# Block-2 attention reordered: NSA units first, output projection split in two by contraction

## What was changed

All NSA units come first, then the DSA units of query block 0, 3, 2, 1. The eight output jobs of K=8 become sixteen of K=4: `out2n` contracts the NSA features, `out2` the DSA features. One `out2n` job is put on TensorE after the value product in each of the unit positions 39, 40, 42, 43, 45, 46, 48 and 49, always in bank 2. ScalarE rounds the weight tile three places on, in the next position behind the copy and the exponentials; GpSimd splits it in that position behind its unit's scaling; VectorE adds the product to the residual there, an addition that comes eight times more in all. The filler matmul is left out of DSA units. The eight `out2` jobs follow the last unit.

```diff
-    jobs += [(("out2", i), 8, SEQ, "dve") for i in range(KD)]
+    jobs += [(("out2n", i), 4, SEQ, "dve") for i in range(KD)]
+    jobs += [(("out2", i), 4, SEQ, "dve") for i in range(KD)]
...
-BLOCK2_ORDER = [("nsa", 3), ("dsa", 3), ("nsa", 2), ("nsa", 1), ("nsa", 0), ("dsa", 0), ("dsa", 2), ("dsa", 1)]
+BLOCK2_ORDER = [("nsa", 3), ("nsa", 2), ("nsa", 1), ("nsa", 0), ("dsa", 0), ("dsa", 3), ("dsa", 2), ("dsa", 1)]
+OUT_NSA_AT = {39: 0, 40: 1, 42: 2, 43: 3, 45: 4, 46: 5, 48: 6, 49: 7}
...
+        def product_bank(key):
+
+            return 2 if key[0] == "out2n" else number[key] % GEMM_BANKS
...
# GpSimd
-                if n == tile_of["out2", 0] + SPLIT_SLOTS:
-                    for u in units2:
+                if n == tile_of["out2n", 0] + SPLIT_SLOTS:
+                    for i, u in enumerate(units2):
                         if u["kind"] != "cmp":
                             scale_probs(u)
+                        if i - 1 in OUT_NSA_AT:
+                            split_weights(n + OUT_NSA_AT[i - 1])
+                if tile_of["out2n", 0] + SPLIT_SLOTS <= n < tile_of["out2", 0] + SPLIT_SLOTS:
+                    continue
...
# TensorE
-                    if u["W"] <= 2 * P:
+                    if u["W"] <= 2 * P and u["kind"] != "dsa":
                         pe.matmul(psG[:, 2, 0:2 * P], ident, CON[:, 0:2 * P], start=True, stop=True)
                     unit_transpose(u)
                     if i:
                         unit_pv(us[i - 1])
+                    if i in OUT_NSA_AT:
+                        product(("out2n", OUT_NSA_AT[i]))
...
# ScalarE
                     unit_copy(u)
                     if i + la < len(us):
                         unit_exp(us[i + la])
+                    if i - 1 in OUT_NSA_AT:
+                        round_after(("out2n", OUT_NSA_AT[i - 1]))
...
# VectorE
                         unit_max(us[i + la])
                     if side:
                         side(i)
+                    if i - 1 in OUT_NSA_AT:
+                        n_ = OUT_NSA_AT[i - 1]
+                        residual(("out2n", n_), n_)
```

More of the change, by code:

```diff
@@ L229, in weight_tile @@
     if kind == "out2":
-        a = w["w_out_2"][0]
-        return cols(np.concatenate([a[:512], pairs(a[512:])]), P * key[1])
+        return cols(w["w_out_2"][0][:512], P * key[1])
+    if kind == "out2n":
+        return cols(pairs(w["w_out_2"][0][512:]), P * key[1])
     if kind in ("xk", "xv", "xq", "xo"):
@@ L716, in moving @@
                 return mH[:, k, :], mL[:, k, :]
+            if kind == "out2n":
+                return Hh[:, 4 + k, :], Hl[:, 4 + k, :]
             return Hh[:, k, :], Hl[:, k, :]
@@ L930, in _ @@
                     norm_low_parts(norm_before[n])
-                if n == tile_of["out2", 0] + SPLIT_SLOTS:
-                    for u in units2:
+                if n == tile_of["out2n", 0] + SPLIT_SLOTS:
+                    for i, u in enumerate(units2):
                         if u["kind"] != "cmp":
                             scale_probs(u)
+                        if i - 1 in OUT_NSA_AT:
+                            split_weights(n + OUT_NSA_AT[i - 1])
+                if tile_of["out2n", 0] + SPLIT_SLOTS <= n < tile_of["out2", 0] + SPLIT_SLOTS:
+                    continue
                 if n >= FIRST_LOWS:
                     split_weights(n)
-        group_total = {"mixer2": units2[-1]["group"] + 1, "x": units["x"][-1]["group"] + 1}
+        group_total = {"nsa": units["nsa", 0][-1]["group"] + 1, "mixer2": units2[-1]["group"] + 1, "x": units["x"][-1]["group"] + 1}
         @block.tensor
@@ L947, in free_bank @@
                     last = jobs[n - GEMM_BANKS][0]
+                    if key[0] == "out2n":
+                        last = ("out2n", key[1] - 1) if key[1] else PROJECTIONS[-1]
+                    elif last[0] == "out2n":
+                        last = ("out2n", KD - 1)
                     who, count = taken[last]
@@ L951, in free_bank @@
                         pe.wait_ge(s_xms, last[1] + 1)
-                return psG[:, n % GEMM_BANKS, 0:jobs[n][2]]
+                return psG[:, product_bank(key), 0:jobs[n][2]]
             def product(key, between=None, reads=None):
@@ L1002, in h_need @@
                     return [(s_p["out"], by_key["p2", "cq1"]["out"])]
+                if kind == "out2n" and key[1] == 0:
+                    return [(s_oe, group_total["nsa"])]
                 if kind == "out2" and key[1] == 0:
```

## The computation

```python
def step(args):                       # one block of 128 queries
    ...
    o_dsa = jnp.einsum('bhqk,bqkd->bqhd', p.astype(vg.dtype), vg)
    ...
    o_nsa = o_cmp * gt[..., 0:1] + o_slc * gt[..., 1:2] + o_win * gt[..., 2:3]
    return jnp.concatenate([o_dsa.reshape(B, Q_BLOCK, -1), o_nsa.reshape(B, Q_BLOCK, -1)], axis=-1)
...
o = jnp.moveaxis(o, 0, 1).reshape(B, L, MIX_WIDTH)
return o @ w_out                      # [512, 1024] @ [1024, 1024]
...
x = x + _hybrid_mixer(_rms_norm(x, norm1_g[l]), ...)
```

## Where the time went without the edit

| | before |
|---|---|
| median of 3 runs | 2568.18 us |
| the 3 runs | 2568.51, 2559.44, 2568.18 us |
| span of the profiled execution (its own time: lowest of the 3 runs is 2559.44) | 2559.6 us |
| granted TensorE clock, mean | 0.984 |
| busy: PE / DVE / ACT / POOL | 2445.6 / 1262.8 / 952.4 / 1228.7 us |
| first score matmul of the block-2 units | 1927.38 us |
| first matmul of the output projection | 2078.09 us |

### Its profile

How to read it: one execution, slowest core, us unless ns; L and a number is a source line. 1 busy time by engine, 2 the same in 40 slices (tenths; PEclk the granted TensorE clock), 3 DMA queues, 4 the chain that set the end, 5 groups by cost and what they waited for, 6 DMA issues and landing times. The chain is left out here.

```text
span 2559.6 us, 33468 instructions
## 1 busy us (share of the span) xinstructions
PE 2445.6 (96%) x12473; PEld 1953.8 (76%) x12473; DVE 1262.8 (49%) x2342; ACT 952.4 (37%) x1490; POOL 1228.7 (48%) x1594
## 2 busy tenths in 40 slices
PE   7999999999999999999999999998888998999998
PEld 5787777888888778876788878877565667788887
DVE  6983653442335668356343243356688844512211
ACT  5333442432322533344232232254336755523321
POOL 3443435555556635353555555565333332555543
PEclk9999999999999999999999999999988999999999
DMA  4232222333322332222233322223210011223222
GB/s 156 83 88 66 87 63 86 105 110 99 99 99 85 104 85 77 81 83 62 88 107 119 100 87 99 93 97 108 90 55 7 2 34 42 96 94 101 96 98 83
DMA packets 80289, 218.60 MB, mean 85 GB/s; under 512 B 15744, under 2 KB 25344, under 8 KB 79616
## 3 DMA queue, kind: packets, MB, share of 16 engines
q1 hardware_dynamic: 60912, 200.96, 24.3%
q10 hardware_dynamic: 19216, 15.51, 2.2%
HBM read 207.78 MB, written 2.10 MB: 82 GB/s over the span
## 5 line engine op out<-in xcount | busy, mean ns | idle before, releaser
L906 POOL TENSOR_TENSOR w_lo<-w_raw,w_hi 128x256 fp32r<-128x256 f32 (+1 forms) x1482 | 1157.7, 811 | 1202.3 <-ACT w_hi L1471 1202.2
L967 PE MATMUL psG<-h_hi,w_hi 128*128 128x512 f32 x1880 | 752.2, 400 | 12.6 <-POOL h_lo L913 3.5
L968 PE MATMUL psG<-h_lo,w_hi 128*128 128x512 f32 x1880 | 736.7, 392 | 0.0
L969 PE MATMUL psG<-h_hi,w_lo 128*128 128x512 f32 x1880 | 735.9, 391 | 0.0
L1471 ACT ACTIVATE w_hi<-w_raw 128x1024 fp32r<-128x1024 f32 (+4 forms) x417 | 404.0, 969 | 501.4 <-PE psG L969 485.3
L967 PEld LDWEIGHTS psG<-h_hi,w_hi 128*128 128x128 f32 x1880 | 356.0, 189 | 105.3 <-issue 17.7
L969 PEld LDWEIGHTS psG<-h_hi,w_lo 128*128 128x128 f32 x1880 | 355.5, 189 | 75.4
L968 PEld LDWEIGHTS psG<-h_lo,w_hi 128*128 128x128 f32 x1880 | 356.0, 189 | 73.1 <-issue 2.7
L967 PE MATMUL psG<-m_hi,w_hi 128*128 128x512 f32 x800 | 311.9, 390 | 1.1 <-DVE m_lo L1951 1.1
L969 PE MATMUL psG<-m_hi,w_lo 128*128 128x512 f32 x800 | 311.5, 389 | 0.0
L968 PE MATMUL psG<-m_lo,w_hi 128*128 128x512 f32 x800 | 311.4, 389 | 0.0
(11 more groups left out here) (356 smaller groups left out, 2718.7 us busy)
## 6 DMA issues: line engine op xcount, KB each, us to landing
w_raw<-wstream SPq DMA_DIRECT2D x327, 512.0 KB, 3.3
w_raw<-wstream SPq DMA_DIRECT2D x64, 256.0 KB, 2.6
w_raw<-wstream SPq DMA_DIRECT2D x16, 384.0 KB, 3.0
work_b<-work_b ACTq DMA_DIRECT2D x16, 256.0 KB, 3.7
work_b<-cmpw ACTq DMA_DIRECT2D x2, 2048.0 KB, 8.2
x<-xT SPq DMA_DIRECT2D x4, 512.0 KB, 7.9
small_work<-ssmp ACTq DMA_DIRECT2D x8, 256.0 KB, 2.6
outT<-x SPq DMA_DIRECT2D x1, 2048.0 KB, 6.3
```

The source lines that it names most:

```text
L906: ins = pool.tensor_tensor(lo[:, c], w[:, c], hi[:, c].bitcast(F32), ALU.subtract)
L967: pe.matmul(out, whi, hi, start=(k == 0), stop=False)
L968: pe.matmul(out, whi, lo, start=False, stop=False)
L969: ins = pe.matmul(out, wlo, hi, start=False, stop=(k == K - 1))
```

## Measured

The edit cost 1.1% of the run time.

| | before | changed kernel |
|---|---|---|
| median | 2566.59 us (4 runs) | 2594.15 us (4 runs) |
| range of the runs | 2559.44 to 2568.51 us | 2591.06 to 2596.12 us |
| profiled execution: its own time, its span | span 2559.6 us | 2591.06 us, span 2589.0 us |
| busy PE / DVE / ACT / POOL | 2445.6 / 1262.8 / 952.4 / 1228.7 us | 2448.4 / 1273.0 / 954.2 / 1232.1 us |
| first score matmul of the units | 1927.38 us | 1928.11 us |

The ratio is 1.0108, 95% interval 1.0091 to 1.0125.

A forecast was written before the change was run, and what follows sets the result against it. No engine alone was taken to limit the DSA units; behind them TensorE alone sets the pace. Terms: +29 and +10 make +39 us in the units, less 21.8 behind them, +17 us: 2585 us, range 2563 to 2603.

The forecast's parts named there:

- The new wait: Among the DSA units, transposes wait for scaling behind a weight split and ScalarE's rounding: about 6 us eight times, +29 us.
- The four positions between: In the four unit positions between the eight turns, TensorE does unit and job in about 5 us: +10 us.
- The saving behind the units: Behind the units, half the contraction is taken away: eight times 2.72 us, 21.8 us saved.
- No room among the units: Units have only some 2 us of slack in 13, so most of the 21.8 us returns even without a new wait.
- The other side: Three weight slots and lookahead let rounding and split run ahead of scaling; jobs fill idle time: some 9 us won, 2559 us.
- Additions on VectorE: The additions on VectorE, 0.69 us each, fit in the waits.

## Looking back

### Why the prediction was right, and where its sizes were off

The prediction was 2585 us, in the range 2563 to 2603, slower; measured were 2594.15 us, ratio 1.0108. The loss was forecast as 17 us and was 27.6 by the medians, 29.4 by the profiled spans. The terms that were off all erred to the same side, so the forecast was not saved by errors that cancel.

The main cause of the loss is the order of the work on GpSimd. The changed kernel has it subtract a weight's low part, which needs ScalarE's rounding of that weight, before it scales the next unit's probabilities; ScalarE rounds only behind the copy that needs the previous unit's transposes. So one unit's transposes wait for the last one's through three engines. In the trace TensorE waits 20.6 us for the scaling in eight waits, and for the same matmuls it is busy 9.5 us longer at a lower granted clock. With nothing changed but that each weight is split one unit later, the waits vanish and the kernel takes 2564.29 us, a ratio of 0.9997 to the kernel before.

Step by step:

- **The new wait.** The prediction built the chain from six durations and gave each of eight turns about 6 us where a unit took 2.4, +29 us. In the trace the eight turns are 7.66, 7.36, 7.22, 6.72, 6.58, 6.30, 4.43 and 4.41 us, 6.3 on average, +31. They are longest in the units of 512 keys and shortest in those of 256, as forecast. The mechanism and its size held. With ScalarE rounding ahead of the exponentials, a turn of 7.36 us became one of 5.75.
- **The four positions between.** The prediction gave them 5 us each, +10. They took 4.54, 8.03, 6.68 and 6.16 us, +16. This is the term that was mis-sized: it was reckoned from units at a granted clock of 1.00, but the last three come right behind waits of 4.2 to 4.6 us, and their first matmuls ran at a granted clock of 0.50. With the splits one unit later, at a granted clock of 1.00, the same four took 4.53, 5.84, 5.21 and 4.45 us, 20.0 together, just as predicted; the 5.4 us between came with the lower clock, for which the prediction's sum has no term.
- **The saving behind the units.** The prediction took off 21.8 us, half of eight 5.44 us jobs. It was 17.8. Of the missing 4, 2.2 are the first jobs at a granted clock of 0.50 (with the splits one unit later, at 1.00, the stretch takes 23.6 us instead of 25.8), and 1.6 is a wait of the next stage's first job for the split of its own, larger tile.
- **No room among the units.** The prediction said that even without a new wait most of the 21.8 us would come back, since TensorE had only some 2 us of slack in 13. It did: with the waits gone, the units are 20.4 us longer than before and the jobs behind them 20.0 us shorter. This is why the change could not win even when mended so.
- **The other side.** The strongest counter-case was that three weight slots and the lookahead keep the splits off the path, so that some 9 us are won. TensorE's 20.6 us of waits for the scaling rule out the first half; for the second, with each split one unit later and no wait for GpSimd left, the kernel was still no faster than before (ratio 0.9997).
- **Additions on VectorE.** They were to fit in the waits. They do, but for one wait of 1.3 us: all jobs among the units use one bank, and the second had to wait for the first one's addition.

Neither the order nor the split projection costs anything that shows when it is made without the jobs among the units: the kernel before with only the units reordered took 2565.89 us (ratio 1.0009), and with reordering and split projection, but all jobs behind the units, 2564.96 us (ratio 1.0004).

All but 0.6 of the 9.5 us of slower TensorE can be placed by comparing the changed kernel with the one that splits one unit later. The positions behind the waits of 4.40, 4.19 and 4.61 us took 2.2, 1.5 and 1.7 us longer, and behind the last wait, of 3.17 us, the end of the units took 1.3 us and the jobs 2.2 us longer. What stays open is what decides whether the clock falls behind a given wait; no run took away the clock's fall and kept the same waits.

### What to carry to other kernels

When work with its own preparation is put among a pipeline's steps, write down for every engine which step now stands in front of which, and follow the preparation round the loop: what counts is not how long the engine is busy with it (here 1.4 us a tile on an engine idle most of the time), but what it waits for while the pipeline's next step stands behind it. Place such a step one turn later, behind the pipeline's step of the next turn. Here GpSimd still waited for the rounding (25.6 us in the eight splits, where it had been 51.8), but the scaling that stood behind each split was not due yet, and TensorE waited for none of them. And before placing a job in "idle" time, compare it with the slack of its own engine: 21.8 us of matmuls put where TensorE was 85% busy saved nothing, even with the waits gone.

### What the runs showed of the hardware

In the middle of a busy kernel the granted clock was lower behind some waits of a few microseconds. In the changed kernel the waits of 4.40, 4.19, 4.61 and 3.17 us before transposes were each followed by 3 to 9 us at a granted clock of 0.50; behind those of 0.30, 1.10, 1.53 and 1.30 us it was 1.00. With ScalarE rounding ahead of the exponentials, it was 1.00 behind waits of 2.79 and 2.57 us, at the same two units as the 4.40 and 4.19, and 0.50 behind those of 3.20 us (from the value products on, 2.9 us long) and 3.15 us (from the transposes on, 9.4 us long). The first matmuls behind the last unit of the changed kernel, which follow the wait of 3.17 us, in the timeline:

```profile
2123.36 1.12 PE L1195 MATMUL psO<-work_b 128*64 128x128 f32 x8 [0.88 <-DVE h_lo L1974]
2125.35 0.76 PE L984 MATMUL psG<-h_hi,w_hi 128*128 128x512 f32 x1 [0.87 <-DVE h_lo L1974]
2125.91 0.63 PE L985 MATMUL psG<-h_lo,w_hi 128*128 128x512 f32 x1
2126.34 0.63 PE L986 MATMUL psG<-h_hi,w_lo 128*128 128x512 f32 x1
2126.76 0.63 PE L984 MATMUL psG<-h_hi,w_hi 128*128 128x512 f32 x1
```

They start 0.43 us apart, at a granted clock of 0.50; from 2130.3 us on, where it is 1.00, matmuls of the same size start 0.23 us apart. The windows around two of the waits, around the last one and the start of the jobs, and last the two stretches behind the wait of 4.40 us, show the granted clock in the seventh number:

```profile
2058.00:2070.00 12.00, 7.60 (x47) 5.74 (x44) 3.92 (x15) 5.42 (x11) 4.08 (x6) 0.72 0.09 22
...
2100.00:2112.00 12.00, 7.39 (x45) 5.60 (x43) 2.62 (x11) 4.74 (x11) 3.23 (x6) 0.72 0.09 24
2116.00:2130.00 14.00, 9.09 (x43) 6.64 (x44) 2.15 (x7) 3.31 (x5) 2.32 (x4) 0.63 0.13 36
...
2063.78:2068.20 4.42, 4.42 (x26) 3.67 (x27) 0.40 (x2) 2.35 (x4) 1.28 (x2) 0.50 0.12 47
2068.57:2079.03 10.46, 8.93 (x56) 6.19 (x54) 4.73 (x16) 3.26 (x6) 2.55 (x4) 1.00 0.03 2
```

So the waits cost 20.6 us, and nearly half as much again, 9.5 us, in slower matmuls behind them. The last two rows have 0.50 and 1.00, so 0.72 or 0.63 is the mean of a window that has both.

The lower clock was also seen without one long wait. In the kernel before, among units of 128 keys, no wait is longer than 1.2 us, and yet from 2033.30 to 2040.40 us the granted clock is 0.52; the two filler matmuls at 2034.10 take 1.22 us where those at 2031.10 took 0.70:

```profile
2030.67 0.49 PE L1124 MATMUL psS<-work_m 64*128 64x128 f32 x4 [1.15 <-DVE stats L2276]
2031.10 0.70 PE L1203 MATMUL psG<-consts 128*128 128x256 f32 x2
...
2032.80 0.44 PE L1176 MATMUL psO<-work_b 128*64 128x128 f32 x4 [0.78 <-DVE h_lo L1951]
2033.37 0.80 PE L1124 MATMUL psG<-work_m 64*128 64x128 f32 x4
2034.10 1.22 PE L1203 MATMUL psG<-consts 128*128 128x256 f32 x2
```

So the lengths above say what these waits did in their place, and are no limit for others.
